# Three key buffers and an earlier update of X in a chunked recurrence; a 33rd expert block that is always computed

## The diff under test

The keys get a third buffer and are loaded one chunk further ahead. On VectorE the update of X at level 3 goes ahead of scaled_keys of the next chunk, and ratio of the next chunk goes to level 4, behind the exponents; on ScalarE its exponential goes behind exp_level(c, 6). In the experts, 33 blocks are unrolled in the pipeline, the 33rd with weights of an expert whose number is read on SyncE; the condition now begins with the 34th.

```diff
-        k_g2, q_a2, k_a2, b_a2 = [buf(n, 2) for n in ("k_g", "q_a", "k_a", "b_a")]
+        k_g3 = buf("k_g", 3)
+        q_a2, k_a2, b_a2 = [buf(n, 2) for n in ("q_a", "k_a", "b_a")]
...
                 def load_keys(c):
-                    if c >= 2:
+                    if c >= 3:
                         for name in ("kk", "kq", "tk", "r"):
-                            wait(sync, name, c - 2)
-                    sync.dma_start(k_g2[:, c % 2], by_channels("gk", c)).then_inc(in_kg[c % 2], 16)
+                            wait(sync, name, c - 3)
+                    sync.dma_start(k_g3[:, c % 3], by_channels("gk", c)).then_inc(in_kg[c % 3], 16)
...
                 load_front(1)
+                load_keys(2)
                 for c in range(1, N_CHUNK):
                     if c < LAST_CHUNK:
                         load_front(c + 1)
                         load_decayed(c + 1)
-                        load_keys(c + 1)
+                    if c + 2 < N_CHUNK:
+                        load_keys(c + 2)
                     load_values(c)
...
                     out_of("u", t, us[:], 3, "us")
+                    exp_level(c, 6)
                     if more:
                         exp_ratio(n)
-                    exp_level(c, 6)
                     exp_b(c)
...
                     product(c, 3)
                     exponents(c, 5)
+                    update_x(c, 3)
                     if more:
                         scaled_keys(n)
-                        ratio(n)
-                    update_x(c, 3)
                     mask(c, 3)
                     update_y(c, 3)
 
                     product(c, 4)
                     exponents(c, 6)
+                    if more:
+                        ratio(n)
                     update_x(c, 4)
...
-    N_STATIC = 6 * N_EXPERT
+    ALWAYS = N_EXPERT + 1
+    N_STATIC = 6 * ALWAYS
...
-            nested(0)
+            nested(1)
...
+                def load_of(e, kind, b):
+                    for c in range(2):
+                        n = nth(kind, b) + c
+                        sync.wait_ge(split, n - RAW + 1)
+                        sync.dma_start(raw[n % RAW].rearrange("p (a n) -> p a n", a=1),
+                                       views[kind][:, bass.ds(e, 1), c * PIECE:(c + 1) * PIECE]
+                                       ).then_inc(loaded[n % RAW], 16)
+
                 for b in range(N_EXPERT):
                     load(GATE, b, b)
                     load(UP, b, b)
                     if b:
                         load(DOWN, b - 1, b - 1)
+                e = sync.value_load(experts[0:1, 0:1], min_val=0, max_val=N_EXPERT - 1)
+                load_of(e, GATE, N_EXPERT)
+                load_of(e, UP, N_EXPERT)
                 load(DOWN, N_EXPERT - 1, N_EXPERT - 1)
+                load_of(e, DOWN, N_EXPERT)
...
```

More of the change, by code:

```diff
@@ L1405, in stage_recurrences @@
         in_a = semaphores(nc, K, "rc_in_a0", "rc_in_a1")
-        in_kg = semaphores(nc, K, "rc_in_kg0", "rc_in_kg1")
+        in_kg = semaphores(nc, K, "rc_in_kg0", "rc_in_kg1", "rc_in_kg2")
         selected, ended, exped, tabled, lower_turned, lower_out, zeroed = semaphores(
@@ L1475, in wait_in_kg @@
         def wait_in_kg(eng, c):
-            eng.wait_ge(in_kg[c % 2], 16 * (c // 2) + 16)
+            eng.wait_ge(in_kg[c % 3], 16 * (c // 3) + 16)
         def step_of(c, lev):
@@ L1741, in scaled_keys @@
                     wait(dve, "kk", n - 1)
-                    dve.tensor_tensor(kb[:], k_g2[:, n % 2], Bb[:], ALU.mult).then_inc(ev["kb"], 1)
+                    dve.tensor_tensor(kb[:], k_g3[:, n % 3], Bb[:], ALU.mult).then_inc(ev["kb"], 1)
                 def ratio(n):
@@ L1998, in k_by_k @@
                     wait(pe, "kda", n - 2)
-                    heads(4, (k_g2[:, n % 2], kb)).then_inc(ev["kk"], 1)
+                    heads(4, (k_g3[:, n % 3], kb)).then_inc(ev["kk"], 1)
                 def k_by_q(n):
@@ L2005, in k_by_q @@
                     wait(pe, "og_out", n - 2)
-                    heads(2, (k_g2[:, n % 2], q_g)).then_inc(ev["kq"], 1)
+                    heads(2, (k_g3[:, n % 3], q_g)).then_inc(ev["kq"], 1)
                 def turn_k(n):
                     wait(pe, "lt", n)
-                    turn(4, k_g2[:, n % 2]).then_inc(ev["tk"], 1)
+                    turn(4, k_g3[:, n % 3]).then_inc(ev["tk"], 1)
                 def turn_v(n):
@@ L2025, in right_side @@
                         wait(pe, "vb", t + 1)
-                    heads(2, (k_g2[:, t % 2], Sg)).then_inc(ev["r"], 1)
+                    heads(2, (k_g3[:, t % 3], Sg)).then_inc(ev["r"], 1)
                 def turn_decayed(t):
@@ L2631, in nth @@
         def nth(kind, b):
-            if b >= N_EXPERT:
-                return N_STATIC + 6 * (b - N_EXPERT) + 2 * kind
+            if b >= ALWAYS:
+                return N_STATIC + 6 * (b - ALWAYS) + 2 * kind
             if kind == DOWN:
@@ L2674, in further @@
                     for kind in (GATE, UP, DOWN):
[L2675 to L2680, removed]
+                        load_of(e, kind, b)
                 over(sync, further)
@@ L2699, in _ @@
                 gather(1)
-                for b in range(N_EXPERT):
-                    if b + 2 <= N_EXPERT:
+                for b in range(ALWAYS):
+                    if b + 2 <= ALWAYS:
                         gather(b + 2)
@@ L2704, in _ @@
                         store(b - 1)
[L2705 to L2708, removed]
+                store(ALWAYS - 1)
+                landed(gathered, ALWAYS)
+                landed(stored, ALWAYS - 2)
+                landed(stored, ALWAYS - 1)
                 def further(b):
@@ L2773, in _ @@
                     hidden(UP, b)
-                    if b + 1 < N_EXPERT:
+                    if b + 1 < ALWAYS:
                         turn_x(b + 1)
@@ L2777, in _ @@
                         down(b - 1)
-                turn_a(N_EXPERT - 1)
-                down(N_EXPERT - 1)
+                turn_a(ALWAYS - 1)
+                down(ALWAYS - 1)
                 def further(b):
@@ L2836, in _ @@
                         y_part(b - 1)
-                a_part(N_EXPERT - 1)
-                y_part(N_EXPERT - 1)
+                a_part(ALWAYS - 1)
+                y_part(ALWAYS - 1)
                 def further(b):
@@ L2882, in _ @@
                     rest(n + 2, n + 3)
-                    if b + 1 < N_EXPERT:
+                    if b + 1 < ALWAYS:
                         x_part(b + 1)
                     gated(b)
-                    if b and b + 1 < N_EXPERT:
+                    if b and b + 1 < ALWAYS:
                         rest(n + 4, n + 5)
-                a_part(N_EXPERT - 1)
+                a_part(ALWAYS - 1)
                 def further(b):
```

## The computation

```python
def gdn_chunk(S, inp):                       # once per chunk, 4 heads
    q, k, v, beta, g = inp
    ...
    ratio = jnp.exp(jnp.where(incl, G[..., :, None] - G[..., None, :], -jnp.inf))
    L = jnp.where(strict, beta[..., :, None] * ratio * jnp.einsum('bhtk,bhsk->bhts', k, k), 0.0)
    rhs = jnp.concatenate([beta[..., None] * v, (beta * jnp.exp(G))[..., None] * k], axis=-1)
    sol = lax.linalg.triangular_solve(jnp.eye(C, dtype=L.dtype) + L, rhs,
                                      left_side=True, lower=True, unit_diagonal=True)
    u0, w = sol[..., :GD_DV], sol[..., GD_DV:]
    u = u0 - jnp.einsum('bhtk,bhkv->bhtv', w, S)
    attn = jnp.einsum('bhtk,bhsk->bhts', q, k) * ratio
    o = jnp.exp(G)[..., None] * jnp.einsum('bhtk,bhkv->bhtv', q, S) + jnp.einsum('bhts,bhsv->bhtv', attn, u)
    ...
    return S_new, o.transpose(0, 2, 1, 3)

def hierarchical_moe(h, ...):                # 32 experts, 2 for each token
    ...                                      # assignments sorted by expert, each expert's padded to blocks of 128
    def expert_block(args):
        xb, e = args
        a = xb @ w_gate[e].astype(xb.dtype)
        u = xb @ w_up[e].astype(xb.dtype)
        return (jax.nn.silu(a) * u) @ w_down[e].astype(xb.dtype)
    y_buf = lax.map(expert_block, (x_buf, blk_expert)).reshape(P, d)
    ...
```

## The kernel as it stood

| what | value |
|---|---|
| median of three runs | 3308.38 us |
| profiled execution, its own time | 3300.34 us |
| its span | 3298.6 us |
| mean granted TensorE clock | 0.925 of full |
| TensorE matmul busy | 2883.4 us (87%) |
| VectorE, ScalarE, GpSimd busy | 1576.3, 1136.7, 705.7 us |
| recurrences, about 1943 to 2300 us: TensorE, VectorE busy | 313.45, 202.42 us |
| granted clock in that stretch | 0.88 |
| one steady stretch of the experts, 3163 to 3181 us: TensorE, VectorE busy | 18.00, 15.91 us of 18 |
| granted clock and DMA share in it | 1.00, 1.01 |

### Its profile

One profiled execution on the slowest core, in us unless ns is written; L12 is line 12 of the kernel. 1 busy time (PEld: TensorE's weight loads), 2 busy tenths in 40 slices (PEclk: granted clock), 3 DMA queues, 4 the chain that ended last, 5 costly groups with the idle time before them and its releaser, 6 DMA issues. The chain is left out here.

```text
span 3298.6 us, 36390 instructions
## 1 busy us (share of the span) xinstructions
PE 2883.4 (87%) x14277; PEld 2404.0 (73%) x14277; DVE 1576.3 (48%) x1542; ACT 1136.7 (34%) x1297; POOL 705.7 (21%) x587
## 2 busy tenths in 40 slices
PE   6997889999989995999879979998799199999992
PEld 3775558888868772888768879987578178888882
DVE  2888432222223325000033956654331478888885
ACT  4110332111112223211123523323212077878873
POOL 5210133222200003322102225544421200110102
PEclk8998989999999997999889978989799599999996
DMA  3100155222124421332131232211230299999994
GB/s 113 48 19 11 41 210 206 75 76 76 63 78 158 138 67 39 108 95 83 58 109 53 75 101 61 72 55 62 99 93 24 110 383 418 411 414 413 415 412 183
DMA packets 252233, 471.91 MB, mean 143 GB/s; under 512 B 16081, under 2 KB 178241, under 8 KB 226769
## 3 DMA queue, kind: packets, MB, share of 16 engines
q1 hardware_dynamic: 222433, 360.91, 30.8%
q0 software_dynamic: 21328, 78.48, 5.9%
q10 hardware_dynamic: 8352, 30.94, 2.3%
HBM read 378.73 MB, written 91.56 MB: 143 GB/s over the span
## 5 line engine op out<-in xcount | busy, mean ns | idle before, releaser
L2856 DVE TENSOR_TENSOR ex_w_lo<-xT,ex_w_hi 128x2048 fp32r<-128x2048 f32 x132 | 302.0, 2289 | 68.6 <-ACT ex_w_hi L2796 64.5
L102 PE MATMUL ps<-hT_hi,ff_w_hi 128*128 128x512 f32 x704 | 277.5, 394 | 11.8 <-POOL hT_lo L322 11.8
L2796 ACT ACTIVATE ex_w_hi<-xT 128x2048 fp32r<-128x2048 f32 x132 | 252.5, 1914 | 101.1 <-PE ps L104 56.9
L104 PE MATMUL ps<-hT_hi,ff_w_lo 128*128 128x512 f32 x704 | 276.1, 392 | 0.0
L103 PE MATMUL ps<-hT_lo,ff_w_hi 128*128 128x512 f32 x704 | 275.9, 392 | 0.0
L102 PE MATMUL ps<-ex_w_hi,ex_X_hi 128*128 128x512 f32 x528 | 212.0, 401 | 14.7 <-DVE ex_X_lo L2861 14.7
L104 PE MATMUL ps<-ex_w_hi,ex_X_lo 128*128 128x512 f32 x528 | 208.7, 395 | 0.0
L103 PE MATMUL ps<-ex_w_lo,ex_X_hi 128*128 128x512 f32 x528 | 208.4, 395 | 0.0
L444 DVE SCALAR_TENSOR_TENSOR y<-mx_u,par,y 128x1024 f32 x120 | 175.6, 1463 | 17.4 <-DVE y L444 1.2
L102 PE MATMUL ps<-hT_hi,ga_w_hi 128*128 128x512 f32 x448 | 176.7, 395 | 2.9 <-POOL hT_lo L322 2.9
L97 POOL TENSOR_TENSOR ff_w_lo<-ff_w,ff_w_hi 128x1024 fp32r<-128x1024 f32 x44 | 105.2, 2392 | 336.6 <-ACT ff_w_hi L92 336.6
(11 more groups left out here) (456 smaller groups left out, 6888.5 us busy)
## 6 DMA issues: line engine op xcount, KB each, us to landing
xT<-in_w_up_dram SPq DMA_DIRECT2D x66, 1024.0 KB, 9.3
ex_raw<-in_w_gate_dram SPq DMA_DIRECT2D x62, 1024.0 KB, 9.0
xT<-in_w_down_dram SPq DMA_DIRECT2D x62, 1024.0 KB, 9.7
scr_y<-ff_zero POOLq DMA_DIRECT2D x1, 24576.0 KB, 75.3
dn_w<-in_w_down_dram SPq DMA_DIRECT2D x44, 512.0 KB, 3.6
scr_y<-ex_yo POOLq DMA_DIRECT2D x33, 512.0 KB, 8.3
ga_w<-in_w_in_dram SPq DMA_DIRECT2D x28, 512.0 KB, 4.0
ff_w<-in_w_gate_dram SPq DMA_DIRECT2D x22, 512.0 KB, 3.8
```

Of the source, the lines that this page charges most:

```text
L102: pe.matmul(out, w_hi, x_hi, start=start, stop=False)
L104: return pe.matmul(out, w_lo, x_hi, start=False, stop=stop)
L2796: act.activation(w.hi[:, n % PART, :], raw[n % RAW], ACT.Copy).then_inc(rounded, 1)
L2856: dve.tensor_tensor(w.lo[:, n % PART, :], raw[n % RAW], w.hi[:, n % PART, :], ALU.subtract).then_inc(split, 1)
```

## Expected

TensorE, fed by VectorE, was taken as the busiest engine in the recurrences. Recurrences 16 us less and experts 12.6 us less take 28.6 us from 3308.4, giving about 3280 us, range 3270 to 3293.

## Timing with the edit

The kernel now needs 1.4% less time.

| kernel | median | lowest to highest | ratio to before, 95% interval |
|---|---|---|---|
| before | 3307.18 us (4 runs) | 3303.93 to 3312.41 us | |
| after | 3259.62 us (4 runs) | 3258.09 to 3262.98 us | 0.9856 [0.9839, 0.9873] |

The profiled execution of after took 3258.53 us with a span of 3256.8 us, so the two traces account for 41.8 us (3298.6 less 3256.8).

A forecast was written before the change was run, and what follows sets the result against it.

The forecast's parts named there:

- TensorE's wait for X: Recurrences, before the level-3 product: TensorE's 14.0 us of waiting over six chunks would all but vanish.
- The lower clock: Recurrences: half-speed stretches cost 1.3 us a chunk, 7.8 us over six; about two thirds, 5 us, would come back.
- New small waits: Recurrences: the later ratio and a denser VectorE would bring small new waits, 3 us taken off the gain.
- That the idle time is what lowers the clock: Recurrences: if TensorE's idle time before the product made the clock fall, six times 1.3 us come back too.
- The third buffer: Recurrences: the third key buffer lets the load go a chunk earlier, sharing in removing the 14.0 us wait.
- the recurrences' sum: Recurrences: waits and clock given back, less small new waits, 16 us less in all.
- The 33rd expert block in the pipeline: Experts: the block adds one period of 17.77 us instead of running alone for 30.88 us, 13.1 us less.
- reading the count: Experts: reading the count behind the last store would cost about 0.5 us, leaving 12.6 us less.
- the end of the pipeline: Experts: the drain would stay as it is when the 33rd block joins the pipeline, part of the 13.1 us saving.
- Slower, if the later ratio held up the triangle: Recurrences: delayed triangle and turn_k idle TensorE 5 us more a chunk, about 3317 us; slower by over 0.2%: chance 0.03.

## Looking back

### Why the prediction missed the size and not the direction

The main cause of the gain is the order on VectorE in the recurrences. With the update of X at level 3 ahead of the scaled keys and of ratio, TensorE no longer idles before the level-4 product, and its clock no longer falls behind that. With this order alone, two key buffers and the experts as before, the kernel took 3275.1 us against 3309.5 us. The change as a whole took 3259.6 us against 3307.2 us, and the 33rd expert block in the pipeline alone was worth 10.1 us. 28.6 us were forecast and 47.6 us measured, and most of the difference is one term, what the clock gives back.

- **TensorE's wait for X would all but vanish, 14.0 us.** Right, in full.
- **The lower clock would give back 5 us, two thirds of six times 1.3 us.** This is the step that failed. TensorE's busy time for the same 1778 matmuls fell by 16.8 us, from 218.95 to 202.19 us. The 1.3 us a chunk came from one stretch of 2.6 us in one chunk. Against the 33.15 us of a chunk at full clock, that chunk's busy time of 34.99 us is 1.8 us too long and not 1.3, as the eight matmuls just ahead of the stretch were slow already (1.54 us against 1.06). It was also one of the two lightest of the six: three others stood 3.1 to 3.5 us over 33.15 us, with the granted clock at 0.50 from 2148 to 2153 us in one of them, and one stood 6.4 us over it, of which about 3 us lay behind a wait for the state Sg. The six come to 20.1 us, where 7.8 us were put down. The cut by a third was too large: the other idle gap, 9 us of waits for Sg, kept 3.3 us of the 20.1 after the change and let the clock stay at 1.00 in four of six chunks.
- **New small waits would take 3 us.** None came; TensorE's waits in the six chunks after the change are the old ones for Sg, 9.1 us, and nothing else. The later ratio was early enough. Without this term and with the clock at its measured size the recurrences' sum is 30.8 us, and the trace has 30.7 us; with this part of the change alone the kernel took 33.8 us less (3275.7 against 3309.5 us).
- **That the idle time is what lowers the clock** was only supposed, and holds. With idle time put back into the kernel after by five added multiplications on VectorE ahead of the update of X, there were 16.1 us of waits, and TensorE's busy time rose by 18.6 us for the same matmuls, from 202.19 to 220.74 us. With the third key buffer in the old order there were 5.7 us of waits and a busy time 9.0 us above 202.19 us. The Trainium skill, in "TensorE: Matmul & The Clock Gate", section "What's actually happening", says that a gate sets the array's clock by how busy it has been lately, with two levels, 1.2 and 2.4 GHz. The trace agrees: the clock falls behind idle gaps, with stretches at 0.50 and at 1.00.
- **The third buffer was given a share in the gain.** It has none once the order is changed: the six chunks take 211.25 us with two key buffers and with three. In the old order, alone, it gave 16 us of the 31 in the chunks (3289.7 us against 3309.5 us timed).
- **The 33rd expert block in the pipeline would give 13.1 us, less 0.5 us for reading the count.** The stage gave 11.6 us. The forecast left the end of the pipeline as it was, and this part missed: the last down product took 1.57 us longer, with the clock at 0.77 on average there, 1.00 before. Behind the last copy 0.7 us were lost (from the copy to the load of the final gain 4.85 us before, 5.5 us after); no run shows whether it is the reading of the count. That is 10.9 us in the trace and 10.1 us timed for this part alone.
- **Slower, if the later ratio held up the triangle.** It didn't: no wait of TensorE goes back to it.

The traces sum to 41.8 us where the medians differ by 47.6 us. The profiled execution of before was one of its faster ones, 3300.3 us where the median is 3307.2 us, and the interval of the ratio reaches from 42 to 53 us. The 5.8 us between them have the size of what the old recurrences vary by: in a trace of the kernel with the experts' part alone, the same six chunks in the old order took 247.35 us, 5.35 us more than in the trace of before, with a half-clock stretch behind three waits for Sg and not one. That this is the 5.8 us is likely and not shown.

### What to carry to other kernels

A short idle gap on TensorE can cost more than itself: price it by TensorE's busy time for the same matmuls over all repetitions, never by one of them, since the slower stretch behind it cost from 1.8 to 3.5 us a chunk here, and a second one came at times behind another gap. Where an engine feeds the critical one, put the operation that the critical one needs ahead of everything that has slack before adding a buffer. Try the order first: here it made the late transfer harmless.

### What the runs showed of the hardware that was not expected

- Idle gaps of 0.95 us can be enough: with the third buffer in the old order, a half-clock stretch followed five of six. All 18 gaps of 1.86 to 2.98 us before that same product, in the traces of before, of the experts' part alone and of the added multiplications, had one behind them. Of the 42 gaps of 1.5 us for Sg, in the same chunks of seven traces, 12 had one. Length alone doesn't decide it; what else does stays open.
- The same 24 matmuls behind the same gap of 1.86 us at the end of the experts ran at 1.00 in one program and at 0.77 in another. The last two copies, which stand around them, are 8.08 to 8.11 us apart in the four programs with 32 blocks in the pipeline and 9.66 to 9.68 us in the three with 33, whatever their recurrences. So it goes with the program; what decides it stays open.
